# Weighing the value sets of the sample attention between the later key sets

## The edit

The value sets of branch b are gathered between the later key sets, and TensorE weighs them between the key steps. The weights of b get a buffer of their own (`wT`), the sums of the weighing go to banks 4 and 5 (`XB`), and what used those banks late (`spread`, the last turning of the outputs) goes to banks 6 and 7. The weights of group 0 are turned ahead of key step NI+23, those of group 1 ahead of NI+36 (NI is 4; NI+0 to NI+31 are the steps of b, NI+32 to NI+39 those of a). VectorE's rounds are dealt out otherwise between the key sets, with 32 in all as before, and ScalarE's `exps(1)` moves from step NI+36 to NI+34.

```diff
--- before.py
+++ after.py
@@ -862,6 +862,7 @@
 
 def sample(nc, s, a):
 
+
     COLS = PAST + SR
     G = NB // 4
     HALF = P * SLOT
@@ -875,11 +876,15 @@
     SOFT = [("b", 0), ("b", 1), ("a", 0), ("a", 1)]
     NSET = {"b": NCK, "a": 2}
     UNITS = [("i", g, f, u) for g in range(G) for f in range(2) for u in range(4)]
-    UNITS += [("b", g, c, u) for g in range(G) for c in range(NCK) for u in range(4)]
-    UNITS += [("a", g, f, u) for g in range(G) for f in range(2) for u in range(4)]
-    UNITS += [("vb", g, c, u) for g in range(G) for c in range(NCK) for u in range(4)]
-    UNITS += [("va", g, f, u) for g in range(G) for f in range(2) for u in range(4)]
+    SETS = [("b", 0, 0), ("b", 0, 1), ("b", 0, 2), ("b", 0, 3), ("b", 1, 0), ("b", 1, 1), ("vb", 0, 0),
+            ("b", 1, 2), ("vb", 0, 1), ("b", 1, 3), ("vb", 0, 2), ("a", 0, 0), ("vb", 0, 3), ("a", 0, 1),
+            ("vb", 1, 0), ("a", 1, 0), ("vb", 1, 1), ("a", 1, 1), ("vb", 1, 2), ("vb", 1, 3),
+            ("va", 0, 0), ("va", 0, 1), ("va", 1, 0), ("va", 1, 1)]
+    UNITS += [(*at, u) for at in SETS for u in range(4)]
     NR = 8
+
+    TURN_AT = {NI + 23: 0, NI + 36: 1}
+    WEIGH_AT = {NI + 24: (0, 0), NI + 28: (0, 1), NI + 32: (0, 2), NI + 34: (0, 3), NI + 36: (1, 0), NI + 38: (1, 1)}
     with ExitStack() as ctx:
         def sb(name, shape, dt=F32):
             return ctx.enter_context(nc.sbuf_tensor(name, shape, dt))
@@ -903,8 +908,9 @@
         total = sb("total_s", [P, 4])
         inv = sb("inv_s", [P, 4])
 
-
-        probT = [kT[:, r].rearrange("p b (e n) -> p (b e) n", n=P) for r in range(2)]
+        wT = sb("wT_s", [P, 4 * NCK, P])
+
+        probT = [wT, wT] + [kT[:, r].rearrange("p b (e n) -> p (b e) n", n=P) for r in range(2)]
         newT = sb("newT_s", [SR, 2, P])
         o = {"b": sb("o_b", [P, G, QW]), "a": sb("o_a", [P, G, KVW])}
         arrived = [sem(f"sm_in{r}") for r in range(NR)]
@@ -962,6 +968,8 @@
                 for h in range(2):
                     if n >= 1:
                         pe.wait_ge(kT_kept, 2 * (n - 1) + h + 1)
+                    if n in TURN_AT:
+                        pe.wait_ge(pT_kept, 3 * TURN_AT[n] + 3)
                     for u in (2 * h, 2 * h + 1):
                         slot, landed = unit_at(kind, g, c, u)
                         if part == 0:
@@ -1027,15 +1035,6 @@
                                                 lg["i"][:, g, c * 512:c * 512 + w], start=(g == 0), stop=(g == G - 1))
                     last.then_inc(row_done, 1)
 
-            turn(0)
-            queries()
-            for n in range(1, NS):
-                turn(n)
-                scores(n - 1)
-                if n - 1 == NI:
-                    index_rows()
-            scores(NS - 1)
-
             def spread(g):
                 pe.wait_ge(bias_ready, 1)
                 for c in range(5):
@@ -1043,14 +1042,17 @@
                     n = 5 * g + c
                     if n >= 2:
                         pe.wait_ge(spread_read, n - 1)
-                    nc.tensor.matmul(bank[:, XB[n % 2], 0:w], const(s, "spread", SR)[:, g * P:(g + 1) * P],
+                    nc.tensor.matmul(bank[:, 6 + n % 2, 0:w], const(s, "spread", SR)[:, g * P:(g + 1) * P],
                                      row[:, c * 512:c * 512 + w], start=True, stop=True).then_inc(spread_done, 1)
 
-            def turn_rows(m):
+            def turn_rows(m, turned):
+
                 x, g = SOFT[m]
                 pe.wait_ge(norm_done, m + 1)
                 for h in range(2):
-                    if m >= 1:
+                    if m < 3:
+                        pe.wait_ge(kT_kept, 2 * turned + h - 1)
+                    else:
                         pe.wait_ge(pT_kept, 3 * m - (1 if h else 0))
                     for k in range(8):
                         at = (8 * h + k) * P
@@ -1064,12 +1066,12 @@
                 x, g = SOFT[m]
                 w = QW if x == "b" else KVW
                 nslot = SLOT_B if x == "b" else SLOT
-                out = bank[:, 6 + m % 2, 0:w]
+                out = bank[:, XB[1 - m % 2], 0:w]
                 if c == 0:
                     pe.wait_ge(pT_kept, 3 * (m + 1))
                     if m < 2:
-                        pe.wait_ge(s_kept, 2 * NI + NBR)
-                        pe.wait_ge(a_kept, NAR)
+                        pe.wait_ge(row_kept, 4)
+                        pe.wait_ge(s_kept, 2 * NI + 2)
                     else:
                         pe.wait_ge(o_read, m - 1)
                 for u in range(4):
@@ -1078,7 +1080,7 @@
                 for e in range(nslot):
                     for u in range(4):
                         slot, _ = unit_at("v" + x, g, c, u)
-                        last = nc.tensor.matmul(out[rows_at(u), :], probT[m % 2][:, c * nslot + e, rows_at(u)],
+                        last = nc.tensor.matmul(out[rows_at(u), :], probT[m][:, c * nslot + e, rows_at(u)],
                                                 ring[:, slot, e * w:(e + 1) * w],
                                                 start=(c == 0 and e == 0), stop=False)
                 last.then_inc(pv_done, 1)
@@ -1089,22 +1091,27 @@
                                                 start=False, stop=True)
                     last.then_inc(pv_done, 1)
 
-            turn_rows(0)
-            weigh(0, 0)
-            weigh(0, 1)
-            weigh(0, 2)
-            turn_rows(1)
-            weigh(0, 3)
-            weigh(1, 0)
-            weigh(1, 1)
+            turn(0)
+            queries()
+            for n in range(1, NS):
+                if n in TURN_AT:
+                    turn_rows(TURN_AT[n], n)
+                if n in WEIGH_AT:
+                    weigh(*WEIGH_AT[n])
+                turn(n)
+                scores(n - 1)
+                if n - 1 == NI:
+                    index_rows()
+            scores(NS - 1)
             weigh(1, 2)
+            weigh(1, 3)
+            pe.wait_ge(a_kept, NAR)
             spread(0)
             spread(1)
-            weigh(1, 3)
-            turn_rows(2)
+            turn_rows(2, NS)
             weigh(2, 0)
             weigh(2, 1)
-            turn_rows(3)
+            turn_rows(3, NS)
             weigh(3, 0)
             weigh(3, 1)
             pe.wait_ge(spread_read, 10)
@@ -1115,7 +1122,7 @@
                         lhsT = o["b"][:, g, j * P:(j + 1) * P] if x == "b" else o["a"][:, g, :]
                         pick = (const(s, "gathered")[:, g * SR:(g + 1) * SR] if x == "b" else
                                 const(s, "gathered_j")[:, (j * G + g) * SR:(j * G + g + 1) * SR])
-                        last = nc.tensor.matmul(bank[:, XB[x == "a"], j * SR:(j + 1) * SR], lhsT, pick,
+                        last = nc.tensor.matmul(bank[:, 6 + (x == "a"), j * SR:(j + 1) * SR], lhsT, pick,
                                                 start=(g == 0), stop=(g == G - 1))
             last.then_inc(oT_done, 1)
 
@@ -1135,6 +1142,18 @@
                 r = (2 * g + f) * 2 + e
                 nc.scalar.copy(lg["a"][:, g, f * HALF + e * 512:f * HALF + e * 512 + 512], bank[:, 6 + r % 2, :])\
                     .then_inc(a_kept, 1)
+
+            def keep_turned(m):
+                if m >= 1:
+                    act.wait_ge(pv_done, pv_before(max(m - 1, 1)))
+                if m >= 2:
+                    act.wait_ge(qk_done, NS)
+                for h in range(2):
+                    act.wait_ge(pT_done, 3 * m + h + 1)
+                    nc.scalar.copy(probT[m][:, 8 * h:8 * h + 8, :].rearrange("p (b e) n -> p b (e n)", b=2),
+                                   bank[:, 2 * h:2 * h + 2, :]).then_inc(pT_kept, 1)
+                act.wait_ge(pT_done, 3 * m + 3)
+                nc.scalar.copy(newT[:, m % 2, :], bank[0:SR, 0, 0:P]).then_inc(pT_kept, 1)
 
             for n in range(NS):
                 if n >= 2:
@@ -1151,25 +1170,13 @@
                         nc.scalar.copy(keys[:, c // 2, c % 2, :, :],
                                        bank[0:SR, XB[c % 2], :].rearrange("r (j p) -> r j p", j=4))\
                             .then_inc(row_kept, 1)
-                if n == NI + 5 * PAIRS:
+                if n == NI + 20:
                     exps(0)
-                if n == NI + NBR * PAIRS + 4:
+                if n == NI + 34:
                     exps(1)
+                if n + 1 in TURN_AT:
+                    keep_turned(TURN_AT[n + 1])
             keep_a(NS - 1)
-
-            def keep_turned(m):
-                if m < 2:
-                    act.wait_ge(qk_done, NS)
-                else:
-                    act.wait_ge(pv_done, pv_before(m - 1))
-                for h in range(2):
-                    act.wait_ge(pT_done, 3 * m + h + 1)
-                    nc.scalar.copy(kT[:, m % 2, 2 * h:2 * h + 2, :], bank[:, 2 * h:2 * h + 2, :]).then_inc(pT_kept, 1)
-                act.wait_ge(pT_done, 3 * m + 3)
-                nc.scalar.copy(newT[:, m % 2, :], bank[0:SR, 0, 0:P]).then_inc(pT_kept, 1)
-
-            keep_turned(0)
```

(29 more changed lines are left out.)

## The program it belongs to

```python
def moba_sample(q, k_new, v_new, pool_k, pool_v, page_table):        # branch b
    past_k = pool_k[page_table].reshape(Bd, PAST_LEN, H_B, HEAD_DIM)
    kmean = past_k.reshape(Bd, nbp, MOBA_BLOCK, H_B, HEAD_DIM).mean(axis=2)
    gate = jnp.einsum('bqhd,bnhd->bqhn', q, kmean)
    _, sel = lax.top_k(gate, n_sel)                                  # 3 blocks of 256 keys
    ...
    return block_attend(q, k_own, v_own, own_mask, k_sel, v_sel, valid)

def dsa_sample(qa, ka_new, va_new, qi, ki_new, wi, pool_k, pool_v, pool_kidx, page_table):   # branch a
    past_kidx = pool_kidx[page_table].reshape(Bd, PAST_LEN, D_IDX)
    score = jnp.concatenate([index_scores(qi, wi, past_kidx, ...), index_scores(qi, wi, ki_new, ...)], axis=-1)
    _, idx = lax.top_k(score, k_top)                                 # 256 of 2052 keys
    ...
    return sparse_gqa(qa, k_sel, v_sel, valid)
```

## The kernel as it stood

| what | value |
|---|---|
| time, median of 3 runs (lowest to highest) | 1335.32 us (1332.71 to 1337.63) |
| the profiled execution: its own time, its span | 1337.45 us, 1335.8 us |
| TensorE busy | 1011.8 us (76%) |
| VectorE busy | 521.7 us (39%) |
| ScalarE busy | 291.5 us (22%) |
| gathers into the ring, first and last issue | 343.9 us, 648.6 us |
| granted TensorE clock, mean | 0.868 |

### Profiler output for the unedited kernel

How to read it: one execution, slowest core, us unless ns; L and a number is a source line. 1 busy time by engine, 2 the same in 40 slices (tenths; PEclk the granted TensorE clock), 3 DMA queues, 4 the chain that set the end, 5 groups by cost and what they waited for, 6 DMA issues and landing times. The chain is left out here.

```text
span 1335.8 us, 14762 instructions
## 1 busy us (share of the span) xinstructions
PE 1011.8 (76%) x5665; PEld 589.9 (44%) x5665; DVE 521.7 (39%) x882; ACT 291.5 (22%) x443; POOL 184.4 (14%) x240
## 2 busy tenths in 40 slices
PE   5999998889679997556679999995077776776720
PEld 4544444667536563112469999452022222222200
DVE  2215885443216979996143330213211111111106
ACT  3112213443136665001100000111001101011102
POOL 4100000000333244331200000000300101011030
PEclk9999998985589999776779999997578889899975
DMA  7212205200377879991584320110299999999963
GB/s 274 80 64 79 81 13 207 83 1 1 95 284 288 342 276 364 383 391 59 179 284 116 95 72 13 48 79 9 82 369 368 376 379 371 372 376 377 367 249 148
DMA packets 149830, 270.20 MB, mean 202 GB/s; under 512 B 18320, under 2 KB 109856, under 8 KB 141584
## 3 DMA queue, kind: packets, MB, share of 16 engines
q1 hardware_dynamic: 126624, 155.59, 34.5%
q0 software_dynamic: 23152, 113.86, 22.6%
HBM read 240.31 MB, written 29.11 MB: 202 GB/s over the span
## 5 line engine op out<-in xcount | busy, mean ns | idle before, releaser
L1853 PE MATMUL bank<-w_gate_up,xT 128*64 128x512 f32 x512 | 131.9, 668 | 47.6 <-DMA w_gate_up<-in_w_e_up 30.8
L637 PE MATMUL bank<-w,hT 128*128 128x512 f32 (+1 forms) x384 | 162.3, 578 | 2.1 <-DMA w<-in_w_in 2.1
L971 PE MATMUL bank<-consts,ring 128*128 128x128 f32 x704 | 95.6, 289 | 20.3 <-ACT kT_s L1144 7.2
L637 PEld LDWEIGHTS bank<-w,hT 128*128 128x128 f32 x384 | 72.6, 194 | 82.4 <-issue 71.3
L971 PEld LDWEIGHTS bank<-consts,ring 128*128 128x128 f32 x704 | 80.6, 147 | 60.3 <-ACT kT_s L1144 34.6
L1144 ACT COPY kT_s<-bank 128x1024 f32<-128x1024 f32 x88 | 86.4, 1016 | 75.9 <-PE bank L971 66.7
L1853 PEld LDWEIGHTS bank<-w_gate_up,xT 128*64 128x64 f32 x512 | 38.9, 152 | 130.4 <-issue 86.0
L1440 PE MATMUL bank<-hT_hi,gate_w_hi 128*128 128x272 f32 x256 | 76.4, 298 | 14.2 <-DVE gate_w_lo L1540 14.2
L1081 PE MATMUL bank<-ring,kT_s 128*32 128x512 f32 (+1 forms) x512 | 56.5, 594 | 37.0 <-DMA ring<-in_cache_v_b,rows_b 29.8
L1440 PE MATMUL bank<-hT_hi,gate_w_lo 128*128 128x272 f32 x256 | 74.8, 292 | 0.0
L1440 PE MATMUL bank<-hT_lo,gate_w_hi 128*128 128x272 f32 x256 | 74.8, 292 | 0.0
(11 more groups left out here) (302 smaller groups left out, 1418.9 us busy)
## 6 DMA issues: line engine op xcount, KB each, us to landing
w_gate_up<-in_w_e_gate SPq DMA_DIRECT2D x64, 512.0 KB, 9.5
w_gate_up<-in_w_e_up SPq DMA_DIRECT2D x64, 512.0 KB, 9.7
w_down<-in_w_e_down SPq DMA_DIRECT2D x32, 1024.0 KB
w<-in_w_in SPq DMA_DIRECT2D x5, 2048.0 KB, 8.3
expert_rows<-zeros SPq DMA_DIRECT2D x17, 512.0 KB, 5.1
gate_w<-in_w_in SPq DMA_DIRECT2D x16, 512.0 KB
expert_rows<-y POOLq DMA_DIRECT2D x16, 512.0 KB, 6.9
w_o<-in_w_out SPq DMA_DIRECT2D x1, 4096.0 KB
```

The source lines that it names most:

```text
L637: last = nc.tensor.matmul(bank[:, n % 4, 0:WID[g]], s.hT[:, k, t * P:(t + 1) * P], w[:, gi % 2, k, 0:WID[g]], start=(k == 0), stop=(k == K ...
L971: last = nc.tensor.transpose(bank[:, u, e * P:(e + 1) * P], ring[:, slot, at:at + P], ident)
L1853: last = nc.tensor.matmul(bank[r, 2, :], xT[:, kk, r], wgu[:, u, part, k, :], start=(kk == 0), stop=(kk == KD - 1))
```

## On the chip

The kernel now needs 1.7% more time.

| | before | after |
|---|---|---|
| time, median of 5 runs (lowest to highest) | 1335.32 us (1329.63 to 1344.58) | 1359.8 us (1344.14 to 1361.16) |
| ratio of the times, 95% interval | | 1.017 (1.012 to 1.022) |
| the profiled execution: its own time, its span | 1337.45 us, 1335.8 us | 1344.14 us, 1342.4 us |

The change made the kernel slower, by 1.2 to 2.2%. The profiled execution of after happens to be the fastest of its five, 15 us under the median. So the same kernel was run again for this study: median 1359.69 us against 1333.72 us, ratio 1.019 (1.013 to 1.026), and there the profiled execution took 1364.4 us, near the others.

A forecast was written before the change was run, and what follows sets the result against it. VectorE's chain of 32 search rounds was taken to end the samples, with the DMA-paced value sets mostly off the path. 1335.3 + 13 (chain) - 6.5 (tail) = 1342 us, in 8 of 10 cases 1332 to 1353.

The forecast's parts named there:

- 13 for the chain: VectorE's search rounds up to the choice: idle before `exps(1)`, the choice comes at 621, 13 us later.
- 6.5 for the tail: Choice to end of samples: saves the 3.4 us weighing wait, 2.1 us for value sets, perhaps 1 us of clock.
- VectorE's chain ends the samples, the weighing has room behind it: In the samples: TensorE, idle 12.5 us, waits for VectorE's 32 rounds; most of what moves is off the path.
- `exps(1)` comes behind four sets: ScalarE's `exps(1)`, after key step NI+34: two b value and two a key sets take 32 us of DMA, until about 543.
- The last two key sets of b are pushed back: VectorE's copies of b scores: the last at about 516 where it was 496; four rounds before each fill that.
- That is 12 us of idleness: VectorE before normalising group 1: needs `exps(1)` at about 531, gets it at about 543, so 12 us idle.

## Review

### Why the prediction was wrong

Forecast were 1342 us, 1332 to 1353, with slower as the likeliest side; measured 1359.8 us. The side was right, the size was not: 6.7 us forecast, 24.5 us measured.

The main cause of the loss is idle time of VectorE in its chain of 32 search rounds, whose end, the choice, the tail of the samples waits for. It stood idle 11.8 us between its first round and the choice before, and 32.4 and 35.5 us in the two profiles after; that stretch grew from 196.5 to 216.6 and 219.9 us. Two things in the interleaved order hold the chain, and either of them is nearly enough. TensorE turned the next key set before it multiplied the last step of the one before, and that key set now comes behind a value set, so one copy of scores waited 14.6 to 14.8 us. And ScalarE made the exponentials of group 1, `exps(1)`, behind a key step that TensorE turns only after it has weighed a value set that lands late; VectorE waited 5.4 to 8.0 us for them. With the order of TensorE mended alone the kernel took 1353.6 us, since the wait for `exps(1)` grew to 16.2 us; with `exps(1)` alone one key step earlier, and so ahead of that weighing, it took 1347.7 us; with both 1330.4 us, against 1333.7 us of the kernel before on that chip.

The forecast was the sum 1335.3 + 13 for the chain - 6.5 for the tail. Both terms were mis-sized. Times in us, counted from the samples' first gather; the third column is the changed kernel with TensorE's order mended alone:

| | forecast | after, two profiles | order mended |
|---|---|---|---|
| `exps(1)` done | 199 | 205.7 and 209.4 | 204.9 |
| from there to the choice | 78 | 77.8 and 77.8 | 77.8 |
| tail | 49 | 51.4 and 58.2 | 54.6 |
| samples in all | 326 | 335.0 and 345.4 | 337.3 |

Point by point, each step of the forecast in short and then what the runs say of it:

- *VectorE's chain ends the samples, the weighing has room behind it.* Right. TensorE stood 12.0 us for the choice in the second profile, as it had for 12.5 us before, with all value sets of b weighed.
- *`exps(1)` comes behind four sets, 12.6 MB at 392 GB/s, so 32 us behind the last key set of b, at 543.* This is the step that failed, and with it the term of 13 us. It was done 7 and 10 us later than that, and the chain grew by 20 and 23 us, for nothing behind `exps(1)` was mis-sized. In the second profile 46 us passed between the landing of that key set (506.7) and the end of `exps(1)` (552.8). For the first three of the four sets the forecast has 27 us, and 33 us passed until the third had landed (539.8): the rate of 392 GB/s was that of a stretch in which only values were gathered; with keys among them it was 309 GB/s in the first profile, and 343 and 286 GB/s in two key stretches of the kernel before. Behind them the forecast has 5 us for the fourth set; but that one had landed meanwhile, and it was TensorE's weighing, the turning, ScalarE's copy and `exps(1)` that took 13 us. The key set itself landed some 4 us earlier than reckoned.
- *The last two key sets of b are pushed back, and the four rounds put before each of their copies fill that.* Wrong as well, but it did not set the time. The first copy held up was that of the set before them, set 5, with only two rounds in front: its scores stand on TensorE behind the turn of set 6, the first key set behind a value set. It waited 14.6 to 14.8 us, the copies of sets 6 and 7 5.3 to 5.6 and 0 us. With TensorE's order mended, VectorE asked for `exps(1)` nearly when the forecast had it (at 532.5 on its scale, forecast 531), and the chain was still 216.5 us. This wait costs its time once `exps(1)` no longer ends later: with `exps(1)` moved alone the chain took 214.0 us, with both mended 201.0.
- *That is 12 us of idleness.* Right in kind. It measured 5.4 and 8.0 us, for `exps(1)` came 7 and 10 us later than thought and VectorE 13 and 14 us; with the earlier wait removed it was 16.2 us.
- *The tail gives back 6.5 us.* Mis-sized. It was 51.4 us in one profile and 58.2 us in the other, against 55.5 us before, so -4 and +3 us. The wait of 3.4 us for the last weighing did vanish. The second part of the tail, though, from `turn_rows(2)` to the end, ran at a granted clock of 0.64 in the slower profile, where it was 0.81 before. TensorE had then stood 12 us idle, as it had before, but no weighing was left to do behind `spread`, and the 22 us behind that pause were at 0.50 throughout, where before the first 24 us were at 0.59. That is the lower level, 1.2 GHz of 2.4. The Trainium skill, page "TensorE: Matmul & The Clock Gate", section "Part 1: The HAM clock gate (the "warmup" mystery)", says that the clock has these two levels and falls to the lower when the engine idles; the trace agrees. That moving the weighing away slows the clock in the tail is argued, not shown. Over all runs the tail was not longer for it: 50.1 to 58.2 us in five profiles with the values gathered early, 55.5 to 56.1 us in three with the old order of gathers.

The 14.8 us stand idle in the trace though rounds that needed nothing of the copy lay right behind it: what counts is the place of a waiting instruction in VectorE's stream. The Trainium skill, page "Perfetto Trace Analysis", section "Tensor Engine Instruction (MATMUL, LD_WEIGHTS)", calls the queues of ScalarE and VectorE strictly first in, first out. No run here shows that rule by itself, since in this kernel every instruction of VectorE also waits, by a semaphore, for the one before it.

What stays open: the run with `exps(1)` alone moved gained 12 us in the median where its chain got only 2.6 and 5.9 us shorter than in the two profiles of the changed kernel. The rest is in its tail (53.0 against 58.2 us) and in the stretch ahead of the samples (338.8 against 343.4 us), and it ran on another chip; whether the change of order has a part in it was not separated. Nor was a run made that keeps the transfers at 392 GB/s, so how the lateness of `exps(1)` divides between transfers and TensorE's order is read from one trace.

### What to carry to other kernels

When transfers are put between those of a software pipeline, look at every statement that runs "next load's work first, then this one's result": the result now waits for a load that comes a whole set later. Follow the stream that ends last instruction by instruction, each wait with the position of what releases it on its own engine: the transfers in front of it are not all, the other work that engine does first counts too. Of several waits in one chain the one that ends last sets the time. Take away waits of one chain together: removing one alone moves most of the time to the next, here 14.4 us won at one wait, of which 8.2 and 4.1 us came back at two later ones.

### What the runs showed of the hardware

The same code differs from execution to execution of one kernel, and the granted clock of TensorE with it: up to the first gather of the samples two profiles of the same kernel took 335.0 and 343.4 us, and their tails 51.4 and 58.2 us. The stretch ahead of that gather in the two, first profile and second:

```profile
0.00:335.00 335.00, 293.99 (x1557) 175.59 (x1557) 161.16 (x417) 103.59 (x208) 27.24 (x58) 0.96 0.24 88
```

```profile
0.00:343.00 343.00, 306.83 (x1557) 186.35 (x1557) 161.23 (x416) 103.62 (x208) 27.22 (x57) 0.91 0.24 86
```

The same 1557 matmuls took 294 us at 0.96 and 307 us at 0.91, while VectorE and ScalarE were busy equally long. So a single profile can be 15 us off the median of its kernel, as the first one of the changed kernel was. In the stretch after the choice the clock of the changed kernel read 0.50, and sixteen transposes right behind it took 3.68 us, where the kernel before, whose stretch ended with a weighing, had 1.97 us for the same sixteen at its start of `turn_rows(2)`; its next sixteen, in `turn_rows(3)`, took 3.50 us too.

The gathers ran at 392 GB/s with the DMA engines 98% busy where only value sets came (520 to 560 us of the kernel before). They ran at 343 and 286 GB/s (89% and 81% busy) in its key stretches, and at 309 GB/s (81%) where the changed kernel gathered keys and values in turn.
